# Starting a seven-product block scheme at unit pair 4 instead of 6 in the gate/up stage

## What was changed

`PLAIN` falls from 12 units to 8, so that the seven-product scheme begins with pair 4 and covers 18 pairs of a layer instead of 16. All four mixes stand behind plain unit 4; the low parts of B11 and T1 and the first weight passes of the first pair stand behind unit 5, the other weight passes behind unit 6; the low parts of the other five token blocks move to the head of the pairs' own loops, where two stood. The order of the token blocks becomes that in which the products need them, and the weight pairs go through three buffers from the start.

```diff
--- before.py
+++ after.py
@@ -50,7 +50,7 @@
 CK_U, CV_U, SK_U, SV_U, WK_U, WV_U, GATE_U = 0, 2, 4, 6, 8, 10, 12
 RING = 4
 SUBK = 11
-PLAIN = 12
+PLAIN = 8
 HK = KC // 2
 HP = HK * P
 HX = HK * TH
@@ -670,7 +670,7 @@
 
 
 
-    TOKENS = ("B11", "T1", "T3", "T2", "T4", "B21", "B22")
+    TOKENS = ("B11", "T1", "T2", "B21", "T3", "B22", "T4")
 
     def __init__(self, c, name, w, raw, high, x_hi, x_lo, ws, sq, ps, scale):
         sem = lambda n: c.nc.alloc_semaphore(f"{name}_{n}")
@@ -696,8 +696,7 @@
         rows = [both(ring, 0, 4 * HP), both(ring, 4 * HP, 4 * HP), both(x_lo, 4 * HP, 4 * HP)]
         self.pair, self.sum, self.w_high = {}, {}, {}
         for p in range(FIRST_PAIR, FF):
-            self.pair[p] = rows[p % 3 if p < FIRST_PAIR + 2 else (p + 2) % 3]
-        self.pair[FIRST_PAIR + 2] = both(raw, xn, 4 * HP)
+            self.pair[p] = rows[(p - FIRST_PAIR) % 3]
         free = FIRST_PAIR * T
         a = [sq[1][:, 0:HP], high[1][:, (FF - 2) * T:(FF - 2) * T + 2 * HP], mixer[1][:, 4 * T:4 * T + 2 * HP],
              mixer[1][:, 4 * T + 2 * HP:4 * T + 4 * HP]]
@@ -780,8 +779,8 @@
 
     def load(self, sp, p):
 
-        if p > FIRST_PAIR + 3:
-            self.done(sp, p - 4 if p < FIRST_PAIR + 6 else p - 3, "P4")
+        if p > FIRST_PAIR + 2:
+            self.done(sp, p - 3, "P4")
         sp.dma_start(self.pair[p][0], self.w[p - FIRST_PAIR:p - FIRST_PAIR + 1].rearrange("o p n -> p (o n)"))\
           .then_inc(self.pair_in[p % 3], 16)
 
@@ -1037,18 +1036,14 @@
             for k in range(HK, KC):
                 pairs.norm(dve, k)
         if n == 4:
-            pairs.mix(dve, "T1")
-            pairs.mix(dve, "T3")
+            for x in ("T1", "T3", "T2", "T4"):
+                pairs.mix(dve, x)
         if n == 5:
-            pairs.mix(dve, "T2")
-            pairs.mix(dve, "T4")
-        if n in (6, 7, 8):
-            for x in {6: ("B11", "T1"), 7: ("T3", "T2"), 8: ("T4",)}[n]:
-                pairs.token_left(dve, x)
-        if n == 9:
+            pairs.token_left(dve, "B11")
+            pairs.token_left(dve, "T1")
             pairs.add_first(dve, FIRST_PAIR)
             pairs.left(dve, FIRST_PAIR, 0)
-        if n == 10:
+        if n == 6:
             pairs.add_second(dve, FIRST_PAIR)
             for x in (1, 2, 3):
                 pairs.left(dve, FIRST_PAIR, x)
@@ -1056,13 +1051,13 @@
     def beside_scalar(self, act, n):
 
         pairs = self.pairs
-        if n in (4, 5, 6):
-            for x in {4: ("B11",), 5: ("T1", "T3"), 6: ("T2", "T4")}[n]:
-                pairs.token_cut(act, x)
-        if n == 9:
+        if n == 4:
+            pairs.token_cut(act, "B11")
+        if n == 5:
+            pairs.token_cut(act, "T1")
             pairs.high_gate(act, FIRST_PAIR)
+        if n == 6:
             pairs.high_pair(act, FIRST_PAIR)
-        if n == 10:
             pairs.high_sum(act, FIRST_PAIR, 0)
             pairs.high_sum(act, FIRST_PAIR, 1)
 
@@ -1070,8 +1065,8 @@
 
         q = self.pairs
         self.used(act, 8 + PLAIN - 1)
-        q.token_cut(act, "B21")
-        q.token_cut(act, "B22")
+        for x in q.TOKENS[2:]:
+            q.token_cut(act, x)
         q.carry(act, FIRST_PAIR, 0)
         act.wait_ge(self.used_h[0], self.ROUNDS + 1)
         for p in range(FIRST_PAIR, LAST_PAIR):
@@ -1108,8 +1103,8 @@
     def pairs_vector(self, dve, cut):
 
         q = self.pairs
-        q.token_left(dve, "B21")
-        q.token_left(dve, "B22")
+        for x in q.TOKENS[2:]:
+            q.token_left(dve, x)
         dve.wait_ge(self.used_h[0], self.ROUNDS + 1)
         for p in range(FIRST_PAIR, LAST_PAIR):
             q.add_first(dve, p + 1)
@@ -1155,10 +1150,8 @@
             sp.wait_ge(c.lo_cut[x], self.done[x] + 2 + self.ROUNDS)
             if x:
                 q.load(sp, p + x - 1)
-        sp.wait_ge(q.token_rest, 5)
-        q.load(sp, p + 2)
         q.done(sp, p, "P1")
-        for p in range(FIRST_PAIR + 3, FF):
+        for p in range(FIRST_PAIR + 2, FF):
             q.load(sp, p)
         for n in range(self.DOWN + (RING if self.nxt is not None else 0)):
             s = n % RING
```

## What the kernel has to compute

```python
D_MODEL = 1024
D_FF = 2816

def swiglu(x, w_gu, w_down):
    a, g = jnp.split(x @ w_gu, 2, axis=-1)
    return (jax.nn.silu(a) * g) @ w_down

# in each layer
hp = hp + rms_norm(swiglu(rms_norm(hp, nw[2]), ffn_w_gu[layer], ffn_w_down[layer]), nw[3])
hs = hs + rms_norm(swiglu(rms_norm(hs, nw[2]), ffn_w_gu[layer], ffn_w_down[layer]), nw[3])
```

## Baseline

| what | value |
|---|---|
| median of 3 runs (lowest to highest) | 1585.52 us (1583.79 to 1587.44) |
| the profiled execution, its span | 1584.0 us, 1582.3 us |
| TensorE (PE) busy | 1502.5 us, 95% |
| VectorE (DVE) busy | 980.2 us, 62% |
| ScalarE (ACT) busy | 697.1 us, 44% |
| GpSimd (POOL) busy | 378.7 us, 24% |
| mean granted TensorE clock | 0.98 |

### Its profile

How to read it: one execution, slowest core, us unless ns; L and a number is a source line. 1 busy time by engine, 2 the same in 40 slices (tenths; PEclk the granted TensorE clock), 3 DMA queues, 4 the chain that set the end, 5 groups by cost and what they waited for, 6 DMA issues and landing times. The chain is left out here.

```text
span 1582.3 us, 38029 instructions
## 1 busy us (share of the span) xinstructions
PE 1502.5 (95%) x15386; PEld 1407.0 (89%) x15386; DVE 980.2 (62%) x1627; ACT 697.1 (44%) x1318; POOL 378.7 (24%) x399
## 2 busy tenths in 40 slices
PE   8999988999899999999998999999799999999996
PEld 7999965666698999999997898899798999999995
DVE  6333037676648887775257677686538888875145
ACT  4111035666634455554245343334345355555242
POOL 0002316777332100000024334343024100000012
PEclk9999899999999999999999999999899999999998
DMA  8887988877431323223253334343240322323252
GB/s 282 282 259 257 370 342 293 269 259 239 165 113 40 108 81 106 100 89 139 90 170 98 108 82 136 107 130 113 74 140 28 121 81 81 108 99 129 92 166 90
DMA packets 84255, 238.80 MB, mean 151 GB/s; under 512 B 17997, under 2 KB 20735, under 8 KB 78673
## 3 DMA queue, kind: packets, MB, share of 16 engines
q1 hardware_dynamic: 77632, 220.23, 41.4%
q0 software_dynamic: 3552, 11.55, 2.0%
q10 hardware_dynamic: 2898, 4.61, 0.9%
HBM read 217.81 MB, written 23.77 MB: 153 GB/s over the span
## 5 line engine op out<-in xcount | busy, mean ns | idle before, releaser
L1465 PE MATMUL layer_ps<-layer_h_two,layer_w 128*128 128x260 f32 x1792 | 295.3, 287 | 15.2 <-DVE layer_h_two L1327 9.5
L1465 PEld LDWEIGHTS layer_ps<-layer_h_two,layer_w 128*128 128x128 f32 x1792 | 256.5, 191 | 18.1 <-DVE layer_w L1323 9.8
L1318 DVE TENSOR_TENSOR layer_w<-ring,layer_w 128x1408 fp32r<-128x1408 f32 (+1 forms) x74 | 111.4, 1506 | 177.0 <-ACT layer_w L1190 176.9
L447 PE MATMUL layer_ps<-layer_x_hi,layer_w 128*128 128x260 f32 x960 | 169.2, 288 | 3.5 <-DVE rec_f L2718 1.5
L1465 PE MATMUL layer_ps<-layer_h_one,layer_w 128*128 128x260 f32 x704 | 170.4, 283 | 0.0
L2437 POOL TENSOR_SCALAR arena<-arena 128x128 f32<-128x128 f32 (+3 forms) x128 | 137.4, 1091 | 61.2 <-DVE arena L2553 61.2
L562 POOL TENSOR_TENSOR squares_summed<-squares_summed,layer_squares 128x260 f32<-128x260 f32 (+1 forms) x24 | 22.9, 955 | 532.7 <-ACT layer_squares L1213 532.7
L447 PEld LDWEIGHTS layer_ps<-layer_x_hi,layer_w 128*128 128x128 f32 x960 | 135.0, 188 | 7.0 <-issue 5.9
L1190 ACT ACTIVATE layer_w<-ring 128x1408 fp32r<-128x1408 f32 (+1 forms) x74 | 93.8, 1268 | 101.1 <-PE layer_ps L1465 101.1
L1465 PEld LDWEIGHTS layer_ps<-layer_h_one,layer_w 128*128 128x128 f32 x704 | 120.4, 188 | 0.1
L1465 PE MATMUL layer_ps<-layer_x_hi,layer_w 128*128 128x260 f32 x640 | 108.9, 287 | 3.9 <-DVE layer_x_lo L625 3.9
(11 more groups left out here) (429 smaller groups left out, 3532.4 us busy)
## 6 DMA issues: line engine op xcount, KB each, us to landing
ring<-in_w_down SPq DMA_DIRECT2D x48, 704.0 KB, 4.1
ring<-in_w_pairs SPq DMA_DIRECT2D x20, 1024.0 KB, 4.9
ring<-in_hgrn_w_in SPq DMA_DIRECT2D x32, 512.0 KB, 6.5
arena<-in_cache_cmp SPq DMA_DIRECT2D x55, 256.0 KB, 5.3
ring<-in_w_gu SPq DMA_DIRECT2D x24, 512.0 KB, 3.5
ring<-in_nsa_w_in SPq DMA_DIRECT2D x21, 512.0 KB, 4.8
layer_x_lo_twin<-in_w_pairs SPq DMA_DIRECT2D x10, 1024.0 KB, 4.9
kv_slot<-in_slc_kv SPq DMA_DIRECT2D x32, 256.0 KB, 4.2
```

Source lines behind the costliest of these rows:

```text
L447: last = pe.matmul(ps[j][:, h, 0:TH], wt[:, s % 2, a], xt[:, x, h * TH:(h + 1) * TH], start=(sub == 0 and k == 0 and part == 0), stop=(sub ...
L1318: dve.tensor_tensor(self.w_lo[slot][:, 0:kcs * P], c.ring[:, s, 0:kcs * P], self.w_hi[slot][:, 0:kcs * P].bitcast(F32), ALU.subtract).then ...
L1465: mm = pe.matmul(bank[:, h, 0:TH], wt[slot][:, a], xt[:, x, COLS[h]], start=start and part == 0, stop=stop and part == 2)
```

## Forecast, written ahead of the run

TensorE bounds the gate/up stage, but VectorE becomes the limit at the switch to products. Per layer -2.9 + 2.9 + 2.1 = +2.1 us, +4.2 for two, rounded up to 1590 us; range 1585.5 to 1593.5, slower 0.65.

## Timing with the edit

About level: a run takes 0.45% more time than it did.

The change made the kernel a little slower: 1591.99 us (median of 8 runs, 1587.36 to 1594.76) against 1584.65 us before (8 runs, 1579.44 to 1587.44), a ratio of 1.0045 with a 95% interval of 1.0025 to 1.0064. The profiled execution took 1594.76 us with a span of 1592.7 us.

A forecast was written before the change was run, and what follows sets the result against it.

The forecast's parts named there:

- the saved matmuls: Gate/up stage: two unit pairs leave the plain form, saving 24 matmuls a layer, 2.9 us, all on the path.
- The first period: From P1 to the next pair's P6: five low parts instead of two delay VectorE's last weight rest, 2.1 us more.
- The idle ahead of the first product: Switch to the products: VectorE evicts the last plain unit late, so TensorE idles 4.0 us instead of 1.1, 2.9 more.
- The sum over VectorE's queued passes: VectorE's passes ahead of plain unit 7's eviction, counted from 516.05, last to about 535.1, including about 1.0 us beside GpSimd.
- the rate of the products: Behind the idle, TensorE alone would need 11.5 us from 536.2 to 547.7, starting a matmul every 0.12 us.
- later periods have slack: Behind the first period, later ones have slack, so the 2.1 us is lost once a layer.
- The extra for ScalarE's five cuts ahead of its first carry: First product period: ScalarE's five cuts precede its first carry; +4.2 us for two layers was rounded up to 1590 us.
- The strongest way to no slowdown: VectorE's passes miss GpSimd's in both places: 2 x 1.0 us less a layer, about 1586 us; same 0.27, faster 0.08.

## Looking back

### Why the prediction was right: VectorE's list took back more than the saved matmuls

The main cause of the slowdown is VectorE's list of passes, from the weight cut behind plain unit 5 to the last weight rest of the second pair, which the change presses against the products. In each layer it held the eviction of the last plain unit back, so that TensorE idled 4.28 us instead of 1.10 ahead of the first product, P1. The first period behind that idle, the eight products from P1 up to P6 of the second pair, became longer by 2.77 and 2.15 us in the two layers. Two limits ran side by side there: the same list, for whose last weight rest P6 waited 0.66 us in the second layer, and TensorE's granted clock, which was 0.50 behind the idle. In the first layer TensorE was never idle in that period, and came to P6 just as the weight rest ended (552.62 and 552.57 us). Idle and period together cost 5.95 and 5.33 us a layer against the 2.9 us of the saved matmuls. With part of that work left out and part of it made earlier, the same 18 pairs ran 0.43% faster than the kernel before; with the new placement around 12 plain units, no matmul saved, the kernel ran 0.60% slower.

- **The saved matmuls, 2.9 us a layer.** They are real. A layer's stage, from VectorE's reciprocal of 520 columns to its first rest pass of the hidden halves, took 212.53 and 212.56 us before. It took 209.72 and 209.60 us in the kernel with the mixes and five low parts left out and two other low parts a unit earlier.
- **The idle ahead of the first product, forecast as 2.9 us more.** It was 3.18 more (4.28 - 1.10), in both layers. The sum over VectorE's queued passes held, with the slowing beside GpSimd: the low part of T1 took 2.34 us beside a GpSimd pass, its neighbour 1.23, and the same happened once more at 538.95 (2.35 us). By the Trainium skill, SBUF — State Buffer, section "Who interferes with whom", a VectorE pass with two SBUF inputs contends with a GpSimd pass that reads SBUF, and the port pair that they share is locked exclusively. The trace agrees: the low part took 1.1 us longer, and ended 1.09 us behind the end of the GpSimd pass (526.35 + 2.14 = 528.49).
- **The first period, forecast as 2.1 us from VectorE's five low parts.** It lost 2.77 and 2.15 us (14.38 and 13.76 us instead of 11.61). VectorE's list is enough for such a loss: where two weight rests were moved behind the eviction, the idle was halved, and from the last plain unit's end to the second pair's P6 it still took 18.05 us, as in the change's second layer (18.04), with P6 waiting 0.66 us for VectorE. In the first layer, though, a second limit that the forecast had not seen took as long: matmuls at half clock filled the period, and with the five low parts left out, a period with as long a half clock took 14.34 us, only 0.04 less. That the loss came near the forecast 2.1 us there is in part luck.
- **The step that failed** is the rate of the products: the prediction let TensorE run at 0.12 us a matmul behind the idle. The granted clock was 0.50 there, 1.2 GHz instead of 2.4, for about 6 us in the first layer and under 3 us in the second, with 0.215 us a matmul. By the Trainium skill, TensorE: Matmul & The Clock Gate, section "What's actually happening", the clock is throttled by default and activity releases it. The trace agrees: 0.50 behind the idle, 0.96 in the stretch from 544.20 us on, with the products running. With the five low parts left out, the half clock alone took 1.0 and 2.5 us of the period. In the change it ran beside VectorE's lateness, so that the two did not add up; in the first layer the slow products also held up ScalarE and so VectorE (a wait of 0.72 us).
- **The sum.** Forecast were 4.2 us for the two layers, rounded to 1590 us. The stages lost 3.05 + 2.45 = 5.5 us, and the medians differ by 7.3, with an interval of 4.0 to 10.1 us (1584.65 times the ratio's). That later periods have slack held: 3.18 + 2.77 - 2.9 is the 3.05 us that the whole first stage lost. The other 1.8 us of the 7.3 stand in no term of the forecast. The extra for ScalarE's five cuts ahead of its first carry, for which the forecast was rounded up, did not show as a wait of its own in the change; it did (1.78 us in the first layer) where two weight rests were moved and the first product started earlier.
- **The strongest way to no slowdown**, VectorE's passes missing GpSimd's, did not come about: they met in both places.

Open is what lies outside the two stages. The profiled execution of the change was 10.4 us longer than that of before, 5.5 of it in the stages; 1.8 came ahead of the first stage and 3.15 between the stages. A second profile of the kernel before came 1.8 us later at the first stage, too, so part of this is the spread of one kernel. But the kernel without mixes and late low parts was 7 us over before with only 1.6 us of it in the stages, and no run here explains the rest.

### What to carry to other kernels

Before a cheaper scheme is begun earlier, add up in program order what every engine must still do ahead of its first two periods: here 62% busy on VectorE hid a list that was longer than the units beside it. Add what a longer idle does to the clock behind it: here a matmul took 0.215 us instead of 0.12, for about 3 us in one layer and 6 in the other. Moving passes inside such a list moves the wait (4.28 us became 2.01, but the way from the last plain unit to the second pair's P6 went only from 18.66 and 18.04 us to 18.05 and 18.02). What helped was taking passes out of it and making others where that engine waits, both in one kernel. Compare stages between landmarks of the trace when the change is smaller than the program's spread.

### What had not been expected

- An idle of 1.1 us left TensorE's clock at full rate, and 3.5 to 4.3 us were followed by the half clock. Behind 2.0 us the clock held through the first product in one layer and fell 1.0 us into it in the other. How long it then stayed low differed between the layers of one kernel: about 6 us and under 3 us in the change, and the other way round without the late low parts.
- Four mixes, spaced 1.15 us, took only 0.7 us off the idle when they were left out (4.24 to 3.53, both without the late low parts), because VectorE then waited 3.93 us for unit 5.
- The low parts of B11 and T1 one unit earlier, with ScalarE's carry ahead of three cuts, were worth 3.7 us a layer (213.37 to 209.72 and 213.34 to 209.60), both without mixes and late low parts: the idle fell by 2.4 us, and the clock held.
